# Half of w_out loaded in bf16 through GpSimd's DMA queue, and the PSUM copy of the mLSTM sums as a VectorE stage of its own

## The chip, the cores and the metric

The kernel runs on all 8 cores of one Trainium2 chip. A core has five engines that run their own instruction lists in parallel: TensorE (PE, matmuls into PSUM), VectorE (DVE), ScalarE (ACT), GpSimd (POOL, here an issuer of DMAs) and SyncE (SP, also an issuer). They wait for one another by semaphores. The time is that of the slowest of the 8 cores, in microseconds on the device. The kernel before takes 1957.59 us, the median of 3 runs (1956.55 to 1963.69). The difference that a measurement of it can tell is about 0.5%, some 10 us.

## The reference, cut to what matters

One layer of a hybrid decoder, for a prompt of 4 x 4096 positions and a sample group of 128 single positions that share all weights:

```
x = x + 1/2 * SwiGLU_1(RMSNorm(x))                     (feed-forward, width 2816)
h = RMSNorm(x); cols = h @ w_in
mLSTM head group (4 heads x 128) | SWA head group (8 q heads x 64, 2 kv heads, window 128, sinks, QK-norm)
x = x + concat(mLSTM_out, SWA_out) @ w_out             (1024 x 1024)
x = x + 1/2 * SwiGLU_2(RMSNorm(x))
```

The mLSTM runs over chunks of 128 positions. In each chunk it needs, beside the numerator, three sums per head and position: the row sum of the weighted scores, the product of q with the normaliser n, and the update of n (`den` and `n_new` below).

```
scores = einsum('bthd,bshd->btsh', qj, kj) * exp(log_intra - m_t)
num = w_inter * einsum('bhvk,bthk->bthv', c, qj) + einsum('btsh,bshv->bthv', scores, vj)
den = w_inter * einsum('bhk,bthk->bth', n, qj) + sum(scores, axis=2)
h = num / maximum(abs(den), exp(-m_t));  h = rmsnorm(h) * out_gain * sigmoid(o)
c_new, n_new = decay * c + k-v products, decay * n + einsum('bsh,bshk->bhk', w_end, kj)
```

The first 512 rows of `w_out` meet the mLSTM output, whose gain `mlstm_out_norm` the kernel multiplies into them; the last 512 rows meet the attention output and are used as they are.

## The kernel before, in words

Two cores share one prompt. Each core runs 43 slots of 128 rows through a feed-forward network in seven passes (`SIZES = [8, 8, 6, 5, 5, 5, 6]`), and 32 chunks of 128 rows through the mixer. Passes 0 to 2 are the first feed-forward for most slots, passes 3 to 6 mostly the second. Chunks 0 to 10 of the mixer only carry the mLSTM state; chunks 11 to 31 (`FULL = 11`) are full. Chunks 11 to 15 are worked in the time of pass 2, chunks 16 to 31 in passes 3 to 5, so mixer pieces and feed-forward pieces stand between one another on every engine. Pass 6 is feed-forward alone. The sample group's 16 rows per core are worked in the time of passes 0 to 2, in buffers that the mixer needs later.

The order of the instructions on each engine is not written by hand. A planner (`Plan`) is given each stage with an engine, an estimated duration, the stages it waits for and, for a PE stage, the stage that reads its PSUM bank and so frees it (`reader`). It plays these through and notes the order in which each engine would start them. There are eight PSUM banks; at most four may be held by feed-forward stages and at most four by the rest. The program then emits each engine's list in that order, with true semaphore waits. An engine never overtakes: what stands behind a waiting instruction waits too. So a changed stage changes the order of everything that the planner placed after it.

`w_out` cannot be loaded at the start, since its place in SBUF (`woutv`, `sb_wout` in the rows) serves the sample group as workspace. When that group's attention output is there (the stages `s_OT`, `s_yTs`, `s_yTm`, `s_kv`), eight pieces of 128 x 1024 float32 are loaded by SP (`stage` 8 to 15, line 747) into three buffers (`wst`), and ACT turns each into bf16 in place (`fold` 8 to 15, lines 1352 to 1357), the first four with the gain. The three buffers lie in a region (`sb_mix` in the rows) that a full mixer chunk uses for q, k^T, the decay matrix and others. So in chunk 11 the ACT stages `q`, `kT`, `D`, `qa` and `o` wait for `fold` 15, and a mixer PSUM bank stays held by each PE result that they have not read.

GpSimd's list holds the weights of the feed-forward (`wgu` line 900, `wd` line 909; a ring of six buffers, float32 in memory, cast to bf16 by the DMA) and the indirect loads of mixer inputs (`ml`, line 935) and of later feed-forward inputs (`xl`, line 921).

Names of lines in the rows: L987 and L994 are the gate and up matmuls of the feed-forward, L1004 the down projection, L956 and L962 the projections of the mixer (L962 is q), L1024 its gates, L1121 to L1123 the matmuls of the stage `sm` (the three sums), L1186 the output projection. L1338 to L1342 are ACT's sigmoid of the feed-forward, in three steps. L1797 is VectorE's copy of the 12 columns of sums out of PSUM, the first of the ten small operations of the DVE stage `sm`; L1423 is ACT's read of q. L1604 is VectorE's helper for any two-operand operation.

## Time and profile before

| | before |
|---|---|
| median of 3 runs | 1957.59 us (1956.55 to 1963.69) |
| the profiled execution, its own time | 1958.87 us |
| its span, slowest core (core 3) | 1957.3 us |
| spans of the 8 cores | 1944.8 to 1957.3 us |
| mean granted TensorE clock of core 3 | 0.991 |
| PE busy | 1855.2 us, 95% |
| PE weight loads | 1077.9 us, 55% |
| DVE busy | 1285.0 us, 66% |
| ACT busy | 1058.0 us, 54% |
| POOL busy | 172.5 us, 9% |

Busy time of an engine is the time in which it executes something; the rest is idle. An idle time of PE matters where the chain of work that ended last runs through PE, and it does for 74% of the span. The span begins at the first instruction and ends with the last; the profiled execution's own time is 1.6 us more than its span.

### The profile page before, as it was taken

Reading aid. Unit: us, or ns where it says so; the run is one execution under the profiler, and the core shown is the slowest. Engines: PE = TensorE matmul, PEld = TensorE weight load, DVE = VectorE, ACT = ScalarE, POOL = GpSimd, SP = SyncE. Lnnn points to the kernel's source line nnn. Section 1 sums busy time; section 2 is a strip of 40 time slices with the busy share of each in tenths; the row PEclk is TensorE's granted clock in tenths of the full one; section 3 lists DMA queues with packets and bytes.
Section 4 is the critical chain, followed back from the end, with each engine's and each line's share of the span. In section 5 each row is a group of like instructions: output and inputs, shape, how many; then the busy total and the mean of one; then the engine's idle time right before and its main releaser. Section 6 shows DMA issues by size and latency. Waiting matters only on the chain.

```text
span 1957.3 us, 44830 instructions; the slowest of 8 cores (1944.8 to 1957.3 us)
## 1 busy us (share of the span) xinstructions
PE 1855.2 (95%) x12829; PEld 1077.9 (55%) x12829; DVE 1285.0 (66%) x3238; ACT 1058.0 (54%) x2328; POOL 172.5 (9%) x270
## 2 busy tenths in 40 slices
PE   4999998998999999999999999999999999999998
PEld 3556554443345565655665655665655565555554
DVE  4442357877975777785687776677765777755444
ACT  5531146432246675765766766766755676564333
POOL 1001000000000100101110101100001000011110
PEclk9999999998998999999999999999999999999999
DMA  9855485355478653535543636642558254376554
GB/s 225 217 120 92 71 206 110 87 98 109 102 159 216 173 109 88 139 67 138 123 97 67 120 67 152 129 89 64 109 108 192 47 130 92 79 149 135 81 93 119
DMA packets 90642, 233.35 MB, mean 119 GB/s; under 512 B 8660, under 2 KB 30472, under 8 KB 89192
## 3 DMA queue, kind: packets, MB, share of 16 engines
q0 software_dynamic: 48048, 137.56, 40.1%
q1 hardware_dynamic: 42360, 92.93, 14.2%
q8 instruction: 116, 1.90, 0.4%
q14 instruction: 118, 0.97, 0.2%
HBM read 313.41 MB, written 45.65 MB: 183 GB/s over the span
## 4 chain that ended last, share of the span: by engine, by line
PE 74%; DVE 13%; issue 5%; ACT 4%; DMA 3%; DVEq 1%; ACTq 0%; SPq 0%; POOL 0%; POOLq 0%
PE ps L1004 19%; PE ps L987 17%; PE ps L994 16%; PE ps L956 8%; PE ps L1186 3%; PE ps L962 2%; DVE sb_xr L1653 1%; DVE sb_sg L1604 1%; DVE sb_scal L1604 1%; DVE sb_actb L1604 1%; DVE sb_scal L1867 1%; DVE ps L1604 1%; PE ps L1072 1%; DMA sb_xm<-y,sb_rowt 1%; DVE sb_mix L1604 1%
## 5 line engine op out<-in xcount | busy, mean ns | idle before, releaser
L987 PE MATMUL ps<-sb_hT,sb_ring 128*128 128x320 bf16 (+5 forms) x2640 | 472.9, 322 | 20.0 <-DVE sb_sg L1604 11.9
L994 PE MATMUL ps<-sb_hT,sb_ring 128*128 128x320 bf16 (+5 forms) x2640 | 472.6, 322 | 14.0 <-DVE sb_actb L1604 6.6
L1004 PE MATMUL ps<-sb_ring,sb_actb 128*128 128x512 bf16 (+1 forms) x1980 | 452.3, 380 | 12.5 <-DVE sb_actb L1604 9.7
L987 PEld LDWEIGHTS ps<-sb_hT,sb_ring 128*128 128x128 bf16 x2640 | 252.4, 98 | 177.9 <-issue 32.3
L994 PEld LDWEIGHTS ps<-sb_hT,sb_ring 128*128 128x128 bf16 x2640 | 252.2, 98 | 169.1 <-issue 24.9
L1338 ACT ACTIVATE sb_sg<-ps 128x320 f32<-128x320 f32 (+5 forms) x276 | 132.6, 480 | 336.4 <-PE ps L987 235.2
L1004 PEld LDWEIGHTS ps<-sb_ring,sb_actb 128*128 128x128 bf16 (+1 forms) x1980 | 186.2, 98 | 230.3 <-issue 24.3
L1653 DVE SCALAR_TENSOR_TENSOR sb_xr<-ps,sb_xr 128x512 f32<-128x512 f32 x344 | 231.1, 686 | 91.7 <-PE ps L1004 87.8
L1604 DVE TENSOR_TENSOR sb_actb<-sb_sg,ps 128x320 bf16<-128x320 f32 (+4 forms) x330 | 177.1, 537 | 136.1 <-PE ps L994 99.6
L1604 DVE TENSOR_TENSOR sb_sg<-sb_sg,ps 128x320 f32<-128x320 f32 (+5 forms) x276 | 148.3, 538 | 139.1 <-ACT sb_sg L1342 136.0
L956 PE MATMUL ps<-sb_win,sb_mix 128*128 128x512 bf16 (+1 forms) x1024 | 220.4, 361 | 2.3 <-DVE sb_mix L1604 0.8
L1340 ACT ACTIVATE sb_sg<-sb_sg 128x320 f32<-128x320 f32 (+5 forms) x276 | 141.9, 514 | 26.2 <-ACT sb_sg L1338 1.1
L1342 ACT ACTIVATE sb_sg<-sb_sg 128x320 f32<-128x320 f32 (+5 forms) x276 | 141.9, 514 | 25.9 <-ACT sb_sg L1340 0.7
L956 PEld LDWEIGHTS ps<-sb_win,sb_mix 128*128 128x128 bf16 x1024 | 95.4, 98 | 94.9 <-issue 5.5
L900 POOL DMA_DIRECT2D sb_ring<-wgu x110 | 60.1, 550 | 855.9 <-PE ps L994 403.1
L1336 ACT ACTIVATE sb_sg<-ps 128x352 f32<-128x352 f32 (+1 forms) x54 | 24.8, 459 | 120.4 <-PE ps L987 119.6
L1519 ACT ACTIVATE sb_mix<-ps,sb_scal 128x256 bf16<-128x256 f32 x168 | 84.2, 551 | 0.0
L1186 PE MATMUL ps<-sb_wout,sb_mix 128*128 128x512 bf16 x336 | 76.4, 379 | 0.4 <-ACT sb_mix L1529 0.4
L1526 ACT ACTIVATE sb_mix<-ps 128x512 bf16<-128x512 bf16 x84 | 49.7, 592 | 41.2 <-PE ps L1160 40.9
L1624 DVE SCALAR_TENSOR_TENSOR sb_hn<-sb_xr,sb_statF,sb_gain 128x1024 bf16<-128x1024 f32 x43 | 55.0, 1280 | 18.8 <-ACT sb_statF L1322 18.6
L1604 DVE TENSOR_TENSOR sb_scal<-sb_scal 128x2 f32<-128x2 f32 (+2 forms) x296 | 46.0, 161 | 30.9 <-ACT sb_scal L1508 1.7
L1604 DVE TENSOR_TENSOR ps<-ps,sb_swamb 128x512 f32<-128x512 f32 x84 | 58.3, 694 | 11.7 <-PE ps L1152 4.2
(280 smaller groups left out, 2057.8 us busy)
## 6 DMA issues: line engine op xcount, KB each, us to landing
sb_ring<-wgu POOLq DMA_DIRECT2D x110, 512.0 KB, 6.9
sb_ring<-wd POOLq DMA_DIRECT2D x55, 512.0 KB, 7.0
sb_ring<-wgux POOLq DMA_DIRECT2D x44, 512.0 KB, 6.2
y<-sb_xr SPq DMA_DIRECT2D x43, 512.0 KB, 5.1
sb_mix<-win SPq DMA_DIRECT2D x8, 1426.0 KB, 14.7
sb_xr<-xin SPq DMA_DIRECT2D x22, 512.0 KB, 14.5
sb_ring<-wdx POOLq DMA_DIRECT2D x22, 512.0 KB, 7.3
x<-sb_xm SPq DMA_DIRECT2D x14, 512.0 KB, 2.7
```

Source lines behind the costliest of these rows:

```text
L900: e.dma_start(out=ring[:, n % RING, :], in_=by_pass(p, wgu1_d, wgux_d, wgu2_d)[j]).then_inc(d_w[n % RING].sem, 16)
L956: m = e.matmul(psb[bk][:, 0:n], hTr[:, dc, :], winv[:, dc, c0:c0 + n], start=dc == 0, stop=dc == 7)
L987: m = e.matmul(ps[:, 0:w], wgu(p, j)[:, 0, dc, :], hTv(p)[:, dc, t0:t0 + w], start=dc == 0, stop=dc == 7)
L994: m = e.matmul(ps[:, 0:w], wgu(p, j)[:, 1, dc, :], hTv(p)[:, dc, t0:t0 + w], start=dc == 0, stop=dc == 7)
L1004: m = e.matmul(ps[0:nt, :], actv[:, jl, i * 128:i * 128 + nt], wd(p, gi, jl)[:, half * 512:(half + 1) * 512], start=jl == 0, stop=jl == nj ...
L1186: m = e.matmul(ps[:, :], yTt[:, fc, :], woutv[:, fc, half * 512:(half + 1) * 512], start=fc == 0, stop=fc == 7)
L1338: e.activation(sg[:, s2, 0:w], ps[:, 0:w], AF.Exp, scale=-1.0).then_inc(*act.up())
L1340: e.activation(sg[:, s2, 0:w], sg[:, s2, 0:w], AF.Ln, bias=1.0).then_inc(*act.up())
L1342: e.activation(sg[:, s2, 0:w], sg[:, s2, 0:w], AF.Exp, scale=-1.0).then_inc(*act.up('sg', p, j, t_))
L1519: a = e.activation(Pb[:, g_, :], pb[:, g_ * 256:(g_ + 1) * 256], AF.Exp, bias=negm[:, hd:hd + 1], scale=rq[:, hd:hd + 1])
L1604: return e.tensor_tensor(*a)
L1653: e.scalar_tensor_tensor(xh, ps[0:rows(p, i), :], 0.5, xh, ALU.mult, ALU.add).then_inc(*dve.up('acc', p, gi, i, half))
```

## The change: what it does

Three things.

1. `fold` and `stage` 12 to 15 are gone. In their place GpSimd issues four DMAs (`wol` 4 to 7) that read float32 rows 512 to 1023 of `w_out` and write them as bf16 straight into `woutv`, after the same four conditions that SP's `stage` 8 waits for. They complete on a semaphore of their own, for which PE waits in the output projection of chunk 11.
2. What waited for `fold` 15 (five ACT stages of chunk 11 and the sample group's output projection) waits for `fold` 11.
3. The copy of the 12 sums out of PSUM becomes a DVE stage `smc`, which the planner can place ahead of the other nine operations of `sm`; it is now what frees the bank of the PE stage `sm`. The nine operations and their waits among themselves stay; the wait for ACT's exponentials (`ex`) stands ahead of them and no longer ahead of the copy.

```diff
-            m('ACT', 'q', 0.65, pe('q', c), c == FULL and act('fold', 15))
+            m('ACT', 'q', 0.65, pe('q', c), c == FULL and act('fold', 11))
...
-            m('PE', 'sm', 0.5, dve('S', c), dve('scal2', c), act('q', c), act('k', c), was(dve('sm', c - 1)), dve('upd', FULL - 1), was(dve('rms2', c - 1)), reader='DVE')
-            m('DVE', 'sm', 1.6, pe('sm', c))
+            m('PE', 'sm', 0.5, dve('S', c), dve('scal2', c), act('q', c), act('k', c), was(dve('sm', c - 1)), dve('upd', FULL - 1), was(dve('rms2', c - 1)), reader=dve('smc', c))
+            m('DVE', 'smc', 0.2, pe('sm', c), was(dve('sm', c - 1)))
+            m('DVE', 'sm', 1.4, dve('smc', c))
...
-            put('PE', ('wo', c, h), 1.75, act('yT', c), rank=r, reader='DVE')
+            put('PE', ('wo', c, h), 1.75, act('yT', c), *[('POOL', ('wol', fc)) for fc in range(4, 8) if c == FULL], rank=r, reader='DVE')
...
-        for k in range(8, 16):
+        for k in range(8, 12):
             SP(15.0, ('stage', k), act('fold', k - 3) if k > 10 else act('s_yTs'), dve('s_yTm'), sp('s_kv'))
             ACT(1.1, ('fold', k), sp('stage', k))
+        for fc in range(4, 8):
+            put('POOL', ('wol', fc), 1.2, pe('s_OT'), act('s_yTs'), dve('s_yTm'), sp('s_kv'), lands=15.0)
...
+            elif it[0] == 'wol':
+
+                fc = it[1]
+                e.wait_ge(*pe.at('s_OT'))
+                e.wait_ge(*act.at('s_yTs'))
+                e.wait_ge(*dve.at('s_yTm'))
+                e.wait_ge(*d_kv.at(2))
+                e.dma_start(out=woutv[:, fc, :], in_=wout_d[fc * 128:(fc + 1) * 128, :]).then_inc(d_wo.sem, 16)
...
                 e.wait_ge(*act.at('yT', c))
+                if c == FULL:
+                    e.wait_ge(*d_wo.at(4))
...
-                    if fc < 4:
-                        e.activation(woutv[:, fc, :], wst[fc % 3], AF.Copy, scale=gonc[:, fc:fc + 1]).then_inc(*act.up('fold', n))
-                    else:
-                        e.activation(woutv[:, fc, :], wst[fc % 3], AF.Copy).then_inc(*act.up('fold', n))
+                    e.activation(woutv[:, fc, :], wst[fc % 3], AF.Copy, scale=gonc[:, fc:fc + 1]).then_inc(*act.up('fold', n))
...
+            elif k == 'smc':
+                c = it[1]
+                e.wait_ge(*pe.at('sm', c))
+                own()
+                e.tensor_copy(smc, psb[BANK[('sm', c)]][:, 0:12]).then_inc(*dve.up('sm', c))
             elif k == 'sm':
                 c = it[1]
                 sc = SC[c % 2]
-                e.wait_ge(*pe.at('sm', c))
                 e.wait_ge(*act.at('ex', c))
-                own()
-                e.tensor_copy(smc, ps[:, 0:12]).then_inc(*dve.up('sm', c))
```

Since the planner places everything anew, the orders change from chunk 11 on, in passes 2 to 5. Line numbers of the changed kernel are higher by 3 on GpSimd, by 11 on PE, by 10 to 13 on ACT and by 8 to 12 on VectorE.

ScalarE's list where chunk 11 begins. `sb_wout<-sb_mix` are the folds, `sb_sg` the feed-forward's sigmoid, L1423 (L1433 in the changed kernel) the read of q. Before:

```order
L1355 ACTIVATE sb_wout<-sb_mix,sb_gonc 128x1024
L1397 ACTIVATE sb_mix<-ps 128x512
L1357 ACTIVATE sb_wout<-sb_mix 128x1024
L1386 ACTIVATE sb_mix<-ps,sb_scal 4x128
L1388 ACTIVATE sb_mix<-sb_mix 4x128
L1463 ACTIVATE sb_mix<-ps 128x128
L1338 ACTIVATE sb_sg<-ps 128x384
L1340 ACTIVATE sb_sg<-sb_sg 128x384
L1342 ACTIVATE sb_sg<-sb_sg 128x384
L1357 ACTIVATE sb_wout<-sb_mix 128x1024
```

The same place in the changed kernel, from the last fold on:

```order
L1367 ACTIVATE sb_wout<-sb_mix,sb_gonc 128x1024
L1433 ACTIVATE sb_mix<-ps 128x512
L1407 ACTIVATE sb_mix<-ps 128x512
L1396 ACTIVATE sb_mix<-ps,sb_scal 4x128
L1398 ACTIVATE sb_mix<-sb_mix 4x128
L1473 ACTIVATE sb_mix<-ps 128x128
L1441 ACTIVATE sb_mix<-ps 128x512
L1351 ACTIVATE sb_sg<-ps 128x384
L1353 ACTIVATE sb_sg<-sb_sg 128x384
L1355 ACTIVATE sb_sg<-sb_sg 128x384
L1481 ACTIVATE sb_mix<-ps 128x2x4x64
```

The read of q follows the fourth fold at once, ahead of the read of k; before it stood behind four more folds and five sigmoids of the feed-forward.

TensorE's list around the decay matrix of chunk 11 (L1072 and L1073; L1083 and L1084 in the changed kernel). Before, it is followed by gate and up tiles of the feed-forward alone:

```order
L1058 MATMUL ps<-sb_identf,sb_mix 128x4 x2
L987 MATMUL ps<-sb_hT,sb_ring 128x384 x8
L994 MATMUL ps<-sb_hT,sb_ring 128x384 x8
L1072 MATMUL ps<-sb_mix,sb_identf 128x128 x4
L1073 MATMUL ps<-sb_maskb,sb_identb 128x512
L987 MATMUL ps<-sb_hT,sb_ring 128x384 x8
L994 MATMUL ps<-sb_hT,sb_ring 128x384 x8
L987 MATMUL ps<-sb_hT,sb_ring 128x384 x8
L994 MATMUL ps<-sb_hT,sb_ring 128x384 x8
L987 MATMUL ps<-sb_hT,sb_ring 128x384 x8
L994 MATMUL ps<-sb_hT,sb_ring 128x384 x8
```

In the changed kernel:

```order
L1069 MATMUL ps<-sb_identf,sb_mix 128x4 x2
L967 MATMUL ps<-sb_win,sb_mix 128x512 x8
L1028 MATMUL ps<-sb_identb,sb_mix 128x128 x8
L1083 MATMUL ps<-sb_mix,sb_identf 128x128 x4
L1084 MATMUL ps<-sb_maskb,sb_identb 128x512
L1096 MATMUL ps<-sb_identb,sb_mix 128x128 x4
L1005 MATMUL ps<-sb_hT,sb_ring 128x384 x8
L1112 MATMUL ps<-sb_mix 128x128 x4
L1151 MATMUL ps<-sb_mix 128x128 x4
L998 MATMUL ps<-sb_hT,sb_ring 128x384 x8
L1005 MATMUL ps<-sb_hT,sb_ring 128x384 x8
L1035 MATMUL ps<-sb_mix,sb_win 36x128 x8
```

The output gate (L967), the transposes of chunk 12's input (L1028), those of the attention queries (L1096) and chunk 12's gates (L1035) now stand there, with single feed-forward tiles between.

GpSimd's list in the time when the sample group ends, before and then changed:

```order
L909 DMA sb_ring<-wd 128x2x1024 x2
L935 DMA sb_xm<-y,sb_rowt 128x1024
L900 DMA sb_ring<-wgu 128x2048 x2
L935 DMA sb_xm<-y,sb_rowt 128x1024
L900 DMA sb_ring<-wgu 128x2048 x2
```

```order
L912 DMA sb_ring<-wd 128x2x1024 x2
L938 DMA sb_xm<-y,sb_rowt 128x1024
L903 DMA sb_ring<-wgu 128x2048
L947 DMA sb_wout<-wout 128x1024 x4
L903 DMA sb_ring<-wgu 128x2048
L938 DMA sb_xm<-y,sb_rowt 128x1024
L903 DMA sb_ring<-wgu 128x2048 x2
```

The four new DMAs stand between two weight loads, ahead of the load of chunk 12's input.

## Rows read from the trace of the kernel before

**Rows 1.** The page: busy time of the engines, and the chain that ended last.
```profile
PE 1855.2 (95%) x12829; PEld 1077.9 (55%) x12829; DVE 1285.0 (66%) x3238; ACT 1058.0 (54%) x2328; POOL 172.5 (9%) x270
PE 74%; DVE 13%; issue 5%; ACT 4%; DMA 3%; DVEq 1%; ACTq 0%; SPq 0%; POOL 0%; POOLq 0%
```

**Rows 2.** Busy time in two stretches: from:to, length, each engine busy (instructions), clock, DMA.
```profile
640.00:960.00 320.00, 309.68 (x2316) 184.23 (x2313) 226.43 (x629) 208.85 (x472) 32.34 (x46) 1.00 0.53 125
960.00:1800.00 840.00, 804.27 (x6249) 503.18 (x6250) 606.27 (x1671) 538.73 (x1274) 78.59 (x119) 1.00 0.50 106
```

**Rows 3.** The same in stretches of 40 us: PE, PEld, DVE, ACT, POOL, clock, DMA share.
```profile
640.00:680.00 40.00, 40.00 (x285) 23.36 (x283) 29.27 (x83) 23.63 (x52) 4.70 (x7) 1.00 0.71 194
680.00:720.00 40.00, 39.73 (x298) 24.55 (x296) 25.17 (x68) 31.71 (x71) 3.24 (x5) 1.00 0.58 117
720.00:760.00 40.00, 38.83 (x275) 20.85 (x273) 32.62 (x100) 21.15 (x48) 2.41 (x4) 1.00 0.20 49
...
840.00:880.00 40.00, 37.81 (x287) 21.74 (x285) 32.55 (x91) 25.76 (x63) 4.04 (x6) 1.00 0.35 71
880.00:920.00 40.00, 38.36 (x256) 21.65 (x257) 25.19 (x57) 23.54 (x47) 3.74 (x5) 1.00 0.46 121
920.00:960.00 40.00, 37.70 (x301) 24.10 (x299) 22.51 (x58) 26.04 (x60) 6.73 (x10) 1.00 0.78 172
960.00:1000.00 40.00, 37.01 (x311) 23.43 (x312) 32.76 (x99) 26.73 (x67) 2.11 (x4) 1.00 0.27 47
1440.00:1480.00 40.00, 36.83 (x271) 24.17 (x270) 21.24 (x46) 24.35 (x53) 4.77 (x8) 1.00 0.65 132
```

**Rows 4.** ScalarE in order of time: start, duration, line [idle before, releaser].
```profile
655.85 1.15 ACT L1355 ACTIVATE sb_wout<-sb_mix,sb_gonc 128x1024 bf16<-128x1024 f32 x1
656.90 1.00 ACT L1379 ACTIVATE sb_mix<-ps 128x1024 bf16<-128x1024 bf16 x1
...
670.22 0.63 ACT L1496 ACTIVATE sb_mix<-sb_mix 128x512 bf16<-128x512 f32 x1 [6.35 <-DVE sb_mix L1831]
670.94 1.15 ACT L1355 ACTIVATE sb_wout<-sb_mix,sb_gonc 128x1024 bf16<-128x1024 f32 x1
...
694.76 0.58 ACT L1423 ACTIVATE sb_mix<-ps 128x512 bf16<-128x512 f32 x1
```

**Rows 5.** ScalarE's folds without gain: times of one, first and last start.
```profile
L1357 ACT ACTIVATE sb_wout<-sb_mix x4: 1056/1057/1057, 674.4 to 692.2; 128x1024 bf16<-128x1024 f32 x4
```

**Rows 6.** TensorE: chunk 11's gates in order of time, and its q projection.
```profile
659.42 0.62 PE L1024 MATMUL ps<-sb_mix,sb_win 128*36 128x128 bf16 x8
...
660.86 1.95 PE L962 MATMUL ps<-sb_mix,sb_win 128*128 128x128 bf16 x32
```

**Rows 7.** SyncE's first three loads of w_out: issues, and their landing.
```profile
L747 SPq DMA_DIRECT2D sb_mix<-wout x3: 328/423/1756, 638.9 to 639.7; - x3
...
DMA to landing us min/median/max: 12.7/14.1/15.6
```

**Rows 8.** The page's DMA queues: packets, MB, share of 16 engines.
```profile
q0 software_dynamic: 48048, 137.56, 40.1%
q1 hardware_dynamic: 42360, 92.93, 14.2%
```

**Rows 9.** GpSimd in order of time: start, duration, line [idle before, releaser].
```profile
637.68 0.95 POOL L900 DMA_DIRECT2D sb_ring<-wgu  x1 [19.96 <-PE ps L994]
640.76 0.54 POOL L900 DMA_DIRECT2D sb_ring<-wgu  x1 [2.12 <-PE ps L1132]
642.16 1.00 POOL L935 DMA_INDIRECT sb_xm<-y,sb_rowt  x1 [0.86 <-DVE sb_sg L1604]
```

**Rows 10.** VectorE's copy of the sums: one copy, and who waited for it.
```profile
L1797 DVE COPY sb_scal<-ps x21: 170/171/172, 703.0 to 1697.5; 128x12 f32<-128x12 f32 x21
...
PE ps L1151: 0.8, 1
PE ps L1109: 0.4, 1
```

More of the change, by code:

```diff
@@ L389, in mixer @@
         m('DVE', 'rms2', 0.2, act('rms2', c))
-        m('ACT', 'o', 2.0, pe('o', c), c == FULL and act('fold', 15))
+        m('ACT', 'o', 2.0, pe('o', c), c == FULL and act('fold', 11))
         m('PE', 'o', 1.75, act('hT', c), was(dve('ybm', c - 1)), reader='ACT')
@@ L1406, in _ @@
                 if c == FULL:
-                    e.wait_ge(*act.at('fold', 15))
+                    e.wait_ge(*act.at('fold', 11))
                 if c > FULL:
@@ L1418, in _ @@
                 if c == FULL:
-                    e.wait_ge(*act.at('fold', 15))
+                    e.wait_ge(*act.at('fold', 11))
                 if c > FULL:
```

18 lines of the change are left out of this document (9 added, 9 removed).

## The prediction, put down before the changed kernel ran

> **What bounds the kernel now.** I read the page first: PE is busy for 1855.2 of 1957.3 us and holds 74% of the chain that ended last, ACT 4% and DMA 3% [rows 1]. So an edit pays only where it removes matmuls or an idle time of PE. This one removes no matmul; idle times are all there is to win. Next I read busy time by stretches, to see how many of them lie behind the place of the change. From 640 to 960 us, where chunks 11 to 15 stand beside pass 2, PE is busy 309.68 of 320 us, so idle 10.3; from 960 to 1800 it is idle 840 - 804.27 = 35.7 [rows 2]. Together 46.0 us, in 29 stretches of 40 us, 1.6 each. Then I read the place itself in finer stretches: from 640 to 720 PE is idle 0.00 + 0.27 us [rows 3]. Where the folds stand, PE waits for nothing.
>
> **The folds that go.** Four folds of 1.057 us leave ACT, 4.2 us between 674.4 and 693.2 us [rows 5]. PE is idle 0.27 us in that whole time [rows 3], because the planner filled it with feed-forward tiles. Value: 0. It has no lower price than 0 and at most the 0.27.
>
> **The wait that moves from the eighth fold to the fourth.** Chunk 11's q projection ends at 660.86 + 1.95 = 662.8 us [rows 6] and ACT reads it at 694.76 [rows 4], so one of the four mixer banks is held for 32 us; k^T, the decay matrix and the attention queries hold the others after it. In the new order the read follows the fourth fold, which ends at 670.94 + 1.15 = 672.1 us [rows 4]. The head of chunk 11 thus moves forward by some 694.8 - 672.1 = 22.7 us. On PE it is again worth 0 by itself: PE worked all through the hold. What it does is change which tiles stand where (below).
>
> **The DMAs.** SP's four loads at 657 us and later go, and four of GpSimd's come at about 639 us, behind one weight load and ahead of the next. What a queue costs follows from its share: GpSimd's queue took 0.401 x 1957.3 = 785 us of all 16 engines for 137.56 MB, 5.7 us a MB; SP's took 0.142 x 1957.3 = 278 us for 92.93 MB, 3.0 us a MB [rows 8]. The new loads write 4 x 256 KB, 1.05 MB in bf16, so 6.0 us (the share is counted by bytes written, as with the weights, which are also cast); the old ones wrote 2.1 MB, 6.3 us. The sum is the same, but 6.0 us more fall into the stretch from 639 on, beside SP's first three loads, which already took up to 15.6 us and so landed by 639.7 + 15.6 = 655.3 [rows 7]. The first fold starts at 655.85, and behind it in ACT's list stands the transpose copy of chunk 11, ending at 657.90 [rows 4], which PE's gates use at 659.42 [rows 6]. If SP's loads have to share with all the new ones, they land by 661.3, the fold starts 5.4 us late, and after the slack of 659.42 - 657.90 = 1.5 PE loses 3.9 us. If they don't, it loses 0. Bounds 0 and +3.9; nothing here excludes either end, and below 0 it can't go, since no transfer gets earlier there that PE waits for. I take +1: the stretch was already full of GpSimd's transfers, three issued between 637.68 and 642.16 [rows 9], and SP's loads had their part nonetheless. The weight load and the indirect load that stand behind the new ones are issued some 4 x 0.54 = 2.2 us late (the time of one issue in [rows 9]) and land up to 6 us later. The cover of the latter is ACT's idle time of 6.35 us before 670.22 [rows 4]; without it chunk 12's norm would hold up the third fold. Value: 0, at most +2.
>
> The trace shows a shared stretch, and its rows can't tell who gives way. By the Trainium skill, "DMA: Bandwidth & Descriptors", section "SWDGE vs HWDGE vs iDMA", each DMA engine takes turns between the queues of the two kinds of issuer, so SP's loads would hardly feel a longer list of GpSimd's; the term would be 0 instead of +1. The section "Rules for kernel authors" of that page speaks against a gain from the move itself: spreading DMAs over several issuers uses the same 16 engines and saves only the issuing engine's time; by that the DMA part of the edit is worth nothing, and with +1 I am a little more pessimistic still.
>
> **The copy as a stage of its own.** The 21 copies stay, 0.171 us each, no instruction is added. PE waited for the copy for 0.8 + 0.4 = 1.2 us in all [rows 10], and with the copy placed freely about half of it may go. On the other side the nine operations behind it can now be put off further, with the norm of the chunk's output behind them; no row shows a wait of PE that they would set, and the price is bounded by the same 1.2 us the other way. Bounds -1.2 and +1.2; I take -0.6.
>
> **The new order.** This is the large unknown term. Chunks 11 to 15 move forward, so the time from about 680 to 760 us gets dense in mixer stages, and the end of pass 2, about 840 to 920 us, thin. A dense pair of stretches in this trace is 920 to 1000, where chunks 16 and 17 start: idle 2.30 + 2.99 = 5.3 us. The pair 680 to 760 has 0.27 + 1.17 = 1.4. So +3.9. The pair 840 to 920 has 2.19 + 1.64 = 3.8; with few mixer stages it would be like 680 to 720, 0.27 each, so -3.3 [rows 3]. Sum +0.6. Chunk 16 can't start before pass 2's first slots are stored, and pass 2 has the same matmuls beside it as before, so the 20 us that chunks 11 to 15 gain are not handed on to passes 3 to 5: there the same tiles are shuffled, and I take their 35.7 us as they are. Bounds of this term for 640 to 960: all eight stretches like the best pair (0.14 each), 1.1 in place of 10.3, -9.2; all eight like 1440 to 1480, one of the worst (3.17), 25.4 in place of 10.3, +15.1 [rows 2, 3].
>
> **Sum.** 0 + 0 + 1 + 0 - 0.6 + 0.6 = +1.0 against the profiled execution's own 1958.9 (span 1957.3 and 1.6 around it), so 1959.9. The median of the runs is 1957.6, 1.3 below that execution, so the forecast in terms of a median is 1958.6; I put 1958.5.
>
> **Rivals.**
> - A, faster: the new order is the better one. With the held banks free, no stage of chunks 11 to 15 has to be squeezed in late, and pass 2's stretch loses its stalls: -9.2 (bound above), with the 1.2 us of waits for the copy -10.4: 1947. For it speaks that before, chunks 12 to 15 had to be done between 700 and 920 us, where idle times are 1.2 to 2.3 a stretch. Against it: chunks 16 to 30 never had such a hold, and their stretches are no better.
> - B, slower: PE runs into ACT. From 680 to 720 ACT was busy 31.71 of 40 us, the most of any of the stretches shown, although the mixer was thin there [rows 3]; in the new order q, k^T, query, gate and decay reads come close together with only single feed-forward tiles between, and each PE stage then waits for a bank that ACT has yet to read. Price: the eight stretches at 3.17 us, +15.1: 1973. It decides once the stalls of 640 to 960 reach 10.3 + 9.8 = 20.1 us, about 2.5 a stretch.
> - C: the new loads hold up the first fold by all of 5.4 us, PE loses 3.9 in place of 1 at 660 us: 1958.5 + 2.9 = 1961.4, no difference to be measured.
> - D: the change doesn't move chunk 11 as it says, because its stages next wait for something else (the load of the fourth piece into a reused buffer, the decay's scalars), and it starts less than 10 us earlier: then only the DMA term is left, 1958.6.
>
> **Chances.** Forecast 0.60, A 0.14, B 0.13, C 0.08, D 0.05. Half a percent (9.8 us: below 1947.8, above 1967.4) is about what a measurement can tell from no change. A gives the faster share, 0.14, with a little of the forecast's own spread 0.16; B the slower one, 0.13, with a little of it 0.14; the same 0.70. The range leaves out the outer half of A and most of B: 1947 to 1970.
>
> **What the profile of the changed kernel would show.** The four ACT folds without gain gone, and ACT's read of q at about 672 us in place of 694.8. The first fold at 656 us if the DMA term is 0, at up to 661 if C is right; GpSimd's four new issues in one row at 639 us. PE's idle time 680 to 760 us at about 5 us, 840 to 920 at about 1, 640 to 960 in all at 11. The output projection of chunk 11 some 10 to 20 us earlier than now, that of chunk 16 not. PE's idle time 960 to 1800 within a few us of 35.7. I am wrong if 640 to 960 has under 3 us or over 20 of idle time, if the time of passes 3 to 5 changes by more than 5 us (then the shuffle that I set to nothing is the result), or if the first fold is on time and the time differs all the same.

## The result: slower by 0.7%, above the range

The changed kernel takes 1972.78 us (median of 4 runs, 1969.84 to 1975.24), the kernel before 1959.28 beside it (1956.55 to 1963.69). The ratio is 1.0066 with a 95% interval of 1.0041 to 1.0092. The forecast was 1958.5 us, the range 1947 to 1970. It missed by 14 us and the range by 3. (Some executions on all eight cores are disturbed by the chip, one or both halves of it running at a lower clock; the ratios here and below leave them out, and only the profile of kv_copies_later is from such a one.)

The page of the changed kernel, on its slowest core (core 0, span 1968.3 us), first the busy times and then the chain that ended last; it answers to [rows 1]:

```profile
PE 1849.6 (94%) x12682; PEld 1079.8 (55%) x12829; DVE 1286.2 (65%) x3238; ACT 1052.9 (53%) x2324; POOL 174.6 (9%) x274
...
PE 74%; DVE 10%; ACT 7%; issue 5%; DMA 2%; DVEq 1%; ACTq 0%; SPq 0%
```

PE is still the bound, ACT has four operations and 5.1 us less to do, and the span is 11.0 us longer. PE's busy sum has to be read with care: of its 12829 matmuls 147 have no record in the trace of this core (12682 are there), and the time of a missing one looks idle. Core 6 lacks as many, and cores 2 and 4 lack 149 each in the trace of before. The two stretches of [rows 2], with the same columns, on core 0, and below on core 2 (span 1967.6 us), which ends as late and has all its records:

```profile
640.00:960.00 320.00, 307.07 (x2241) 182.41 (x2266) 222.50 (x611) 201.62 (x462) 32.83 (x47) 0.99 0.53 121
960.00:1800.00 840.00, 795.59 (x6158) 501.08 (x6228) 602.10 (x1670) 538.23 (x1276) 78.25 (x118) 0.99 0.50 106
```

```profile
640.00:960.00 320.00, 308.78 (x2281) 183.47 (x2280) 222.04 (x609) 201.99 (x462) 32.06 (x46) 0.99 0.54 121
960.00:1800.00 840.00, 799.65 (x6217) 499.54 (x6215) 602.07 (x1669) 539.07 (x1273) 79.06 (x119) 0.99 0.50 106
```

On core 0 PE seems idle 12.9 and 44.4 us, but 25 and 70 matmuls have no record there. On core 2 it is idle 11.2 and 40.4 us. Over the six cores that have all their records, the first stretch has 9.0 to 11.2 us idle (before, on six such cores, 9.3 to 10.3) and the second 36.1 to 40.4 (before 34.9 to 35.8), in the mean 2.3 us more than before. The granted clock, which read 1.00 in both, is now 0.99. How much the clock takes shows best over all cores. Of the changed kernel, span and mean granted clock:

```profile
core 0: 1968.3 us, clock 0.987
core 1: 1953.2 us, clock 0.993
...
die 0 (median of its cores): 1960.9 us, clock 0.990
die 1 (median of its cores): 1959.6 us, clock 0.990
```

And of the kernel before:

```profile
die 0 (median of its cores): 1950.5 us, clock 0.994
die 1 (median of its cores): 1948.6 us, clock 0.995
```

The mean of the eight spans went from 1949.9 to 1960.0 us, that of the eight clocks from 0.9943 to 0.9900. If PE had had work through all of it, the lost clock would be (1 - 0.9943) x 1950 = 11.1 us before and (1 - 0.9900) x 1960 = 19.6 now: up to 8.5 of the 10.1 us. Behind 640 us alone, half of the time at the lower clock is 1.1 us a core before and 8.7 now; with the 2.3 us of idle time that makes the 10.1 us, as far as such a sum can. So most of the loss is matmuls that run at half speed, and little is idle time. The time of the kernel is that of its slowest core; in this run the cores lie in two groups, near 1952 and near 1967.5. Which core is in which group changes from run to run.

### The profile page after: what moved, and what is told of

Its sections match the earlier page's. It is cut to its first block, busy times and chain, and to the rows that moved or that the text cites. A ratio compares the mean times of both kernels' runs of the same rounds, so it can differ in the third digit from the quotient of the medians.

```text
span 1968.3 us, 44685 instructions; the slowest of 8 cores (1949.8 to 1968.3 us)
## 1 busy us (share of the span) xinstructions
PE 1849.6 (94%) x12682; PEld 1079.8 (55%) x12829; DVE 1286.2 (65%) x3238; ACT 1052.9 (53%) x2324; POOL 174.6 (9%) x274
## 4 chain that ended last, share of the span: by engine, by line
PE 74%; DVE 10%; ACT 7%; issue 5%; DMA 2%; DVEq 1%; ACTq 0%; SPq 0%
PE ps L1015 18%; PE ps L998 17%; PE ps L1005 17%; PE ps L967 9%; PE ps L1199 3%; PE ps L973 2%; DVE sb_xr L1663 1%; DMA sb_wout<-sC 1%; ACT sb_sg L1351 1%; ACT sb_sg L1353 1%; DVE sb_sg L1614 1%; PE ps L1083 1%; DVE sb_scal L1879 1%; PE ps L1171 1%; DVE ps L1614 1%
## 5 line engine op out<-in xcount | busy, mean ns | idle before, releaser
L998 PE MATMUL ps<-sb_hT,sb_ring 128*128 128x320 bf16 (+5 forms) x2630 | 472.2, 323 | 19.9 <-DVE sb_sg L1614 9.6
L1005 PE MATMUL ps<-sb_hT,sb_ring 128*128 128x320 bf16 (+5 forms) x2634 | 470.6, 322 | 13.1 <-DVE sb_wout L1614 8.7
L1015 PE MATMUL ps<-sb_ring,sb_actb 128*128 128x512 bf16 (+1 forms) x1922 | 442.2, 381 | 16.7 <-DVE sb_actb L1614 7.4
L998 PEld LDWEIGHTS ps<-sb_hT,sb_ring 128*128 128x128 bf16 x2640 | 252.2, 99 | 175.1 <-issue 30.4
L1005 PEld LDWEIGHTS ps<-sb_hT,sb_ring 128*128 128x128 bf16 x2640 | 253.0, 98 | 166.0 <-issue 22.2
L967 PE MATMUL ps<-sb_win,sb_mix 128*128 128x512 bf16 (+1 forms) x965 | 211.7, 363 | 7.9 <-issue 2.6
L967 PEld LDWEIGHTS ps<-sb_win,sb_mix 128*128 128x128 bf16 x1024 | 96.4, 98 | 96.7 <-issue 7.6
L1199 PE MATMUL ps<-sb_wout,sb_mix 128*128 128x512 bf16 x322 | 73.9, 379 | 0.7
L912 POOL DMA_DIRECT2D sb_ring<-wd x55 | 39.5, 720 | 313.1 <-PE ps L1005 222.6
```

The costliest lines, as they stand in the source:

```text
L967: m = e.matmul(psb[bk][:, 0:n], hTr[:, dc, :], winv[:, dc, c0:c0 + n], start=dc == 0, stop=dc == 7)
L998: m = e.matmul(ps[:, 0:w], wgu(p, j)[:, 0, dc, :], hTv(p)[:, dc, t0:t0 + w], start=dc == 0, stop=dc == 7)
L1005: m = e.matmul(ps[:, 0:w], wgu(p, j)[:, 1, dc, :], hTv(p)[:, dc, t0:t0 + w], start=dc == 0, stop=dc == 7)
L1015: m = e.matmul(ps[0:nt, :], actv[:, jl, i * 128:i * 128 + nt], wd(p, gi, jl)[:, half * 512:(half + 1) * 512], start=jl == 0, stop=jl == nj ...
L1199: m = e.matmul(ps[:, :], yTt[:, fc, :], woutv[:, fc, half * 512:(half + 1) * 512], start=fc == 0, stop=fc == 7)
```

## What happened where the change was made

ScalarE in order of time, start and duration (L1367 is the fold, L1433 the read of q; [rows 4] and [rows 5] are the same place before):

```profile
654.54 1.15 ACT L1367 ACTIVATE sb_wout<-sb_mix,sb_gonc 128x1024 bf16<-128x1024 f32 x1
...
673.59 1.15 ACT L1367 ACTIVATE sb_wout<-sb_mix,sb_gonc 128x1024 bf16<-128x1024 f32 x1
674.83 0.60 ACT L1433 ACTIVATE sb_mix<-ps 128x512 bf16<-128x512 f32 x1
```

The first fold starts at 654.54 (655.85 before) with no idle time ahead of it, so SyncE's loads were not held up. The read of q follows the fourth fold, at 674.8 and not at 694.8. GpSimd at that time, with [rows 9] before:

```profile
636.37 0.95 POOL L903 DMA_DIRECT2D sb_ring<-wgu  x1 [19.66 <-PE ps L1005]
638.08 1.88 POOL L947 DMA_DIRECT2D sb_wout<-wout  x3 [0.75 <-ACT sb_sg L1351]
640.41 0.53 POOL L947 DMA_DIRECT2D sb_wout<-wout  x1 [0.46 <-DVE sb_scal L1834]
640.94 0.54 POOL L903 DMA_DIRECT2D sb_ring<-wgu  x1
642.31 0.99 POOL L938 DMA_INDIRECT sb_xm<-y,sb_rowt  x1 [0.84 <-issue]
```

The four loads stand there as forecast; the indirect load behind them is issued at 642.31, against 642.16 before. VectorE's copy of the sums (L1805), the operations of one line and who waited for them, answers to [rows 10]:

```profile
L1805 DVE COPY sb_scal<-ps x21: 170/171/171, 703.6 to 1706.8; 128x12 f32<-128x12 f32 x21
...
PE ps L1180: 0.2, 1
```

PE's 1.2 us of waits for the copy are 0.2 now. One cost stands beside these. The indirect load (L938) brings chunk 12's input. Before, it landed 9.3 to 11.2 us after its issue on every core; behind the four new DMAs it takes 14.8 to 17.9 us on the four cores where it can be read. On cores 0, 2 and 5 chunk 12's norm (L1378) waits for it at the head of ScalarE's list for 2.3 to 3.8 us. The third fold stands behind the norm, and the mLSTM's small matmuls (L1143) wait on PE for that fold, 2.0, 2.2 and 0.75 us. Core 2, ScalarE, TensorE and a window:

```profile
659.54 1.06 ACT L1378 ACTIVATE sb_mix<-sb_xm 128x1024 bf16<-128x1024 f32 x1 [3.81 <-DMA sb_xm<-y,sb_rowt]
663.95 0.24 PE L1143 MATMUL ps<-sb_sc,sb_mix 128*128 128x1 bf16 x4 [2.23 <-ACT sb_wout L1367]
665.00:670.00 5.00, 5.00 (x20) 2.14 (x19) 3.46 (x10) 0.00 (x0) 0.00 (x0) 0.66 0.05 19
```

On cores 0 and 2 the granted clock falls for 3.4 us behind that wait. Before, no core has either wait. It is the loads that make it and not the new order: held_order (below), which has the loads and the order of before, shows it too, here on its core 5:

```profile
656.73 1.06 ACT L1375 ACTIVATE sb_mix<-sb_xm 128x1024 bf16<-128x1024 f32 x1 [2.91 <-DMA sb_xm<-y,sb_rowt]
661.13 0.24 PE L1140 MATMUL ps<-sb_sc,sb_mix 128*128 128x1 bf16 x4 [1.33 <-ACT sb_wout L1364]
```

To follow the order, I read the end of each chunk's output projection (L1186, then L1199) on core 1. Chunk 11: 745 before, 732 now. Chunk 15: 908 and 887. Chunk 16: 1000 and 1004. Chunk 17: 1046 and 1056. Chunk 31: 1730 and 1737. So chunks 11 to 15 moved forward by 13 to 26 us, chunk 16 has none of it, and at chunk 17 the changed kernel is 10 us late.

## Where the time went in passes 3 to 5

TensorE of core 0 near 1040 us in order of time; in brackets the idle time ahead of it and what ended it (L1096 attention queries, L1180 `pv`, L1112 `qC`, L1132 `sm`, L998 and L1005 gate and up tiles):

```profile
1038.08 1.25 PE L1005 MATMUL ps<-sb_hT,sb_ring 128*128 128x320 bf16 x8
1039.37 0.38 PE L1096 MATMUL ps<-sb_identb,sb_mix 128*128 128x128 bf16 x4
1041.72 0.19 PE L1180 MATMUL ps<-sb_mix 128*128 128x65 bf16 x1 [1.97 <-ACT sb_sg L1353]
...
1043.18 0.58 PE L1112 MATMUL ps<-sb_mix 128*128 128x128 bf16 x4 [1.17 <-DVE sb_scal L1614]
1044.42 0.16 PE L1132 MATMUL ps<-sb_onesb,sb_mix 128*128 128x1 bf16 x1 [0.66 <-ACT sb_scal L1493]
...
1044.74 2.29 PE L998 MATMUL ps<-sb_hT,sb_ring 128*128 128x320 bf16 x8
```

The new list of PE has four short stages of the mixer behind one another here, with no tile of the feed-forward between (`g` and `u` are gate and up tiles; the others are mixer stages with the number of their chunk):

```
before, chunk 18: pv 17,2  qC 18  g  S 18  PT 17,3  u  upd 18  o 18  g  num 18  u  qaT 18  sm 18
changed:          sc 17,3  S 18  u  qaT 18  pv 17,2  qC 18  sm 18  g  upd 18  num 18  PT 17,3  o 18
```

Of these four, each of the last three waits 0.7 to 2.0 us, 3.8 in all; I call such a row of waits a cluster. The same place in windows of 5 us (columns as in [rows 3]):

```profile
1040.00:1045.00 5.00, 1.45 (x22) 1.03 (x23) 4.13 (x11) 3.86 (x11) 0.40 (x1) 0.77 0.64 105
1045.00:1050.00 5.00, 4.78 (x25) 3.09 (x25) 4.04 (x18) 1.86 (x4) 0.00 (x0) 0.54 0.02 5
```

Before, on its slowest core (core 3):

```profile
1040.00:1045.00 5.00, 4.44 (x44) 3.17 (x43) 3.58 (x17) 4.25 (x10) 0.00 (x0) 1.00 0.56 105
```

PE is busy 1.45 of 5 us, the granted clock falls to 1.2 GHz, and the gate tile behind takes 2.29 us instead of 1.25. This fall stands on all eight cores (3 or 7 us long), one near 1285 us on seven, and in the kernel before there is none between 640 and 1500 us on any core. There PE's emptiest 5 us still held 2.9 us of work. (There are later ones near 1560 us in both kernels, on four cores before and on five now.) The Trainium skill, "TensorE: Matmul & The Clock Gate", section "Part 1: The HAM clock gate (the "warmup" mystery)", says that the clock follows how busy the array has been and has two levels only; the trace agrees: its records of the granted clock hold 1.2 and 2.4 GHz and nothing between, and 2.29 is 1.83 times 1.25.

Four cores, those that end near 1967.5 (0, 2, 5 and 6), have a third place. On core 2, in windows, then ScalarE and TensorE:

```profile
1605.00:1610.00 5.00, 5.00 (x41) 2.83 (x40) 4.41 (x11) 2.07 (x5) 0.00 (x0) 1.00 1.33 555
...
1615.00:1620.00 5.00, 0.43 (x2) 0.00 (x0) 3.53 (x5) 4.34 (x13) 0.00 (x0) 0.75 0.01 2
1620.00:1625.00 5.00, 4.62 (x21) 2.30 (x22) 3.57 (x9) 3.79 (x10) 0.00 (x0) 0.57 0.00 0
```

```profile
1614.00 1.06 ACT L1378 ACTIVATE sb_mix<-sb_xm 128x1024 bf16<-128x1024 f32 x1 [5.73 <-DMA sb_xm<-y,sb_rowt]
```

```profile
1620.38 0.58 PE L1171 MATMUL ps<-sb_identb,sb_mix 128*128 128x128 bf16 x4 [4.96 <-ACT sb_mix L1529]
```

The norm of chunk 29 waits at the head of ScalarE for its row load, issued at 1597.16, while SyncE's copies of the old caches (1 MB each, issued at 1599.34 and 1599.93) keep the DMA engines at a share of 1.33 (a transfer's time is counted in the window where it starts, so a share can pass 1). On core 1 the load is issued at 1589.59, and the norm starts at 1600.91 without a wait. There too the copies follow 2.3 us behind the load (1591.89), and the load lands in 6.2 us; so how close the copies follow is not what tells the two cores apart, and what does stays open.

## The experiments

Ratios are to the kernel before on the same chips; the mean span is that over the eight cores of the profiled run, so it is not moved by which core is slowest. It is that of one run: over the runs of one kernel it varies by some 3 to 6 us (copy_alone 1953.5 to 1959.1), and differences of that size in this column say nothing. An "order" here is each engine's list together with the PSUM banks that the planner gives out with it.

| kernel | ratio, 95% interval | mean span, mean clock |
|---|---|---|
| before | 1 | 1949.9, 0.9943 |
| the changed kernel | 1.0066 [1.0041, 1.0092] | 1960.0, 0.9900 |
| held_order | 1.0003 [0.9977, 1.0029] | 1951.3, 0.9934 |
| new_until_chunk15 | 1.0019 [1.0009, 1.0029] | 1952.6, 0.9938 |
| loads_alone | 1.0023 [1.0010, 1.0035] | 1952.5, 0.9922 |
| copy_alone | 1.0063 [1.0043, 1.0082] | 1953.5, 0.9902 |
| new_behind_chunk15 | 1.0072 [1.0051, 1.0093] | 1960.8, 0.9891 |
| estimate_nudged | 1.0053 [1.0036, 1.0070] | 1960.8, 0.9904 |
| kv_copies_later | 1.0072 [1.0056, 1.0088] | not compared |
| copy_alone_kv_later | 1.0048 [1.0033, 1.0062] | 1959.5, 0.9899 |
| new_pass3_alone | 1.0048 [1.0033, 1.0063] | 1956.7, 0.9921 |
| new_from_pass4 | 1.0077 [1.0057, 1.0096] | 1958.6, 0.9914 |
| changed_banks_oldest | 0.9967 [0.9956, 0.9977] | 1943.8, 0.9900 |
| held_banks_oldest | 0.9879 [0.9861, 0.9896] | 1928.4, 0.9941 |
| place1_filled | 1.0086 [1.0061, 1.0110] | 1959.4, 0.9904 |
| changed_banks_oldest_kv_later | 0.9978 [0.9966, 0.9990] | 1942.7, 0.9909 |
| before_banks_oldest | 0.9883 [0.9858, 0.9909] | 1925.9, 0.9945 |

**The change's parts with the order of before.** All loads, the copy and the moved waits of the change, but each engine's list taken from the old plan:

```diff
+    orders = plan_old()[0].orders      # the planner of before
+    # out: fold and stage 12 to 15; in: wol 4 to 7 on POOL, smc ahead of each sm on DVE
```

> All parts of the change, but every engine keeps the order of the kernel before: the four folds and their loads are left out of it, the four GpSimd loads stand where the change has them, the copy stands right ahead of the rest of its stage. Theory O (the new order costs the 13 us: three places behind chunk 15 where TensorE waits in a cluster and its clock falls): within 4 us of before, ratio 0.998 to 1.002, no core with a clock fall near 1040 or 1285 us. Rival L (the loads themselves, bunched at 639 us, cost it): slower by 6 us or more, with the first fold 3 us late or more.

Measured 1.0003. The loads and the copy cost at most 0.3% and bring at most as little; what costs is the order.

**Which part of the order.** The changed order up to the output projection of chunk 15 and that of before behind it, and the other way round:

```diff
+    joined(plan(), plan_held(), C1)     # new_until_chunk15
+    joined(plan_held(), plan(), C1)     # new_behind_chunk15
```

`plan_held()` is the list of held_order, C1 the cut behind the output projection of chunk 15.

> The changed kernel's order up to the output projection of chunk 15, the order of before behind it. Theory O: the clusters at 1040, 1285 and 1616 us are gone, within 5 us of before (1955 to 1964). Rival H (the dense head of chunks 11 to 15 is what costs): 8 us or more slower than before, as the whole change.

> The loads and the copy of the change, with the order of before up to the output projection of chunk 15 and the changed order behind it (passes 3 to 5). Theory N (the loss is made by the new order behind chunk 15): ratio to before 1.005 to 1.007, every core with a fall of TensorE's granted clock near 1035 and one near 1285 us and a stretch there in which TensorE is idle for over half of 5 us; the mean clock loss behind 640 us rises from 1.1 us of before to 7 or more. Rival E (the new order ahead of chunk 15 and what it leaves late are needed as well): ratio under 1.003 and no such falls.

1.0019 and 1.0072: the new order behind chunk 15 is enough for the whole loss, and its profile shows a clock fall near 1035 and one near 1280 us on all eight cores. The dense start of chunk 11 costs at most 0.3%.

**One edit alone, with its own plan.** The loads through GpSimd with the copy left inside `sm`; and the stage `smc` with all eight folds kept:

```diff
-            m('DVE', 'smc', 0.2, pe('sm', c), was(dve('sm', c - 1)))
-            m('DVE', 'sm', 1.4, dve('smc', c))
+            m('DVE', 'sm', 1.6, pe('sm', c))                # loads_alone
```

> The loads moved to GpSimd and planned anew, the copy left as the first operation of its stage. Theory O: its order behind chunk 15 is another one again, so its time says what this order is worth: 1950 to 1975, and it follows the count of places where TensorE is busy under 3 of 5 us (two in the kernel before behind 640 us, three more in the changed one). Rival L: slower by 6 us or more at unchanged count.

> The copy as a stage of its own, eight folds on ScalarE as before, planned anew. Theory O: 1950 to 1975 by its order, with the time following the clusters and clock falls. Rival S (the split itself delays the rest of the sums, and the norm behind them): slower by 5 us or more, with TensorE's or VectorE's waits on the rest of the stage longer than before.

1.0023 and 1.0063. The small edit, one DVE stage cut in two, costs nearly all, though it adds no instruction. It has the cluster near 1030 us. (The range that I had given both, 1950 to 1975 us, was too wide to test anything.)

**A control without any change of the work.** The kernel before, with one estimate of the planner changed:

```diff
-            m('DVE', 'sm', 1.6, pe('sm', c))
+            m('DVE', 'sm', 1.4, pe('sm', c))
```

> Control: the kernel before, with nothing changed but one number of the planner (the estimate for the stage with the sums, 1.6 to 1.4), so the same work in another order. Theory R (any reshuffle of this order moves the time by some tenths of a per cent, since the shown order of before has few clusters of waits): ratio between 1.001 and 1.008, with falls of the granted clock that before does not have. Rival I (orders are interchangeable, the change's own parts matter): ratio 0.9985 to 1.0015.

1.0053, with the same instructions in the same number. TensorE of its core 3 near 1040 us:

```profile
1038.33 0.19 PE L1169 MATMUL ps<-sb_mix 128*128 128x65 bf16 x1 [1.56 <-DVE sb_mix L1604]
...
1039.78 0.58 PE L1101 MATMUL ps<-sb_mix 128*128 128x128 bf16 x4 [1.17 <-DVE sb_scal L1604]
1041.03 0.16 PE L1121 MATMUL ps<-sb_onesb,sb_mix 128*128 128x1 bf16 x1 [0.66 <-DVE sb_sg L1604]
```

It is the cluster of the changed kernel: `pv`, `qC`, `sm` in a row, with nearly the same waits. So the copy's stage costs nothing as an instruction; a shorter estimate for `sm` brings the planner to another order. I tried four orders from a new plan of the whole, and each was slower than that of before, by 0.2 to 0.7%. This doesn't show that every one would be.

**The loss by passes.** The changed order only from chunk 15 to the end of pass 3, and only from pass 4 on:

```diff
+    joined(joined(plan_held(), plan(), C1), plan_held(), C2)   # new_pass3_alone
+    joined(plan_held(), plan(), C2)                            # new_from_pass4
```

C2 is the cut behind the last down tile of pass 3.

> Loads and copy of the change; the changed order only from behind the output projection of chunk 15 to the last down tile of pass 3 (about 890 to 1050 us), the order of before ahead of it and behind it. It has the place near 1035 us (qaT, pv, qC and sm in a row on TensorE) and not those near 1285 and 1616. Theory P (the loss is the sum over places of a cluster of waits with the fall of the clock behind it): ratio to before 1.002 to 1.004, a fall near 1035 on every core, none near 1285. Rival Q (only what stands behind pass 3 costs): ratio under 1.0015.

> Loads and copy of the change; the order of before up to the last down tile of pass 3, the changed order behind it. It has the places near 1285 and, on late cores, 1616, and not that near 1035. Theory P: ratio 1.003 to 1.005, and this ratio and that of new_pass3_alone, each less 1, add up to about the 0.007 of the new order behind chunk 15. Rival Q: ratio 1.006 to 1.008.

Theory P missed both ratios, and rival Q hit only the second. The places are where they were foretold (a fall near 1040 on all cores in the first and none in the second, near 1280 the other way round), but 1.0048 and 1.0077 add up to 1.0125, not to 1.0072. In mean spans over all runs, each against the kernel before beside it, held_order is 1.1 us longer, new_pass3_alone 6.9, new_from_pass4 9.4 and new_behind_chunk15 10.7: beyond held_order the two parts cost 5.8 and 8.3 us and the whole 9.6. Neither theory fits: each part of the new order costs, and the two costs don't add up. Why they don't stays open.

**The stall near 1616 us.** The changed kernel, then copy_alone, then changed_banks_oldest (below), each with SyncE's two cache copies behind the store of chunk 30:

```diff
+    sp = planned[0].orders['SP']
+    sp.remove(('kvold',))
+    sp.insert(sp.index(('mst', 30)) + 1, ('kvold',))
```

> The changed kernel with one difference: the two copies of the old caches (sk<-cK, sv<-cV) stand on SyncE's queue behind the store of chunk 30 instead of at 1599 us. Theory C (on late cores the row load of chunk 29 shares the DMA engines with these copies, hn of chunk 29 waits for it at the head of ScalarE, TensorE stalls near 1616 us and drops to 1.2 GHz; this sets the slowest core): the stall near 1616 goes, the slow cores end 5 to 10 us earlier, ratio to before 1.002 to 1.004 instead of 1.0066. Rival D (the slow cores are late for what happens before, and only show it there): ratio stays at 1.005 to 1.007.

> The copy as its own stage with all eight plain copies of w_out kept and its own new order (copy_alone, ratio 1.0063), with the copies of the old caches behind the store of chunk 30. Theory C: the stall of the slow cores near 1606 us goes, ratio 0.998 to 1.002, since without clock loss this order's mean span was 1935 us against 1939 of before. Rival D: ratio stays over 1.005.

> The changed order with the oldest free bank (changed_banks_oldest, ratio 0.9967, in whose profile the cores with the stall near 1600 us ended at 1945 to 1956 and those without at 1932 to 1935) and with the copies of the old caches on SyncE's queue behind the store of chunk 30. Theory C2 (the stall near 1600 sets the slowest core): no core with TensorE busy under 1 of 5 us near 1600, all cores within 10 us of 1935, ratio 0.990 to 0.994. Rival D2 (late cores are late in any case, or the copies cost as much behind): ratio 0.995 to 0.998.

The stall went in all three, and the time stayed: 1.0072 for 1.0066, 1.0048 for 1.0063, 0.9978 for 0.9967. No pair of intervals is apart, so the ratios that theories C and C2 gave were missed. The copies have a price in the new place too: PE waits there for the weights of pass 5's last tiles, 3.3 to 5.1 us on each core of changed_banks_oldest_kv_later and not at all in the changed kernel. Its core 1:

```profile
1719.35 0.59 PE L1016 MATMUL ps<-sb_ring,sb_actb 128*128 128x512 bf16 x2 [0.91 <-DMA sb_ring<-wd]
1722.46 3.83 PE L1016 MATMUL ps<-sb_ring,sb_actb 128*128 128x512 bf16 x17 [2.52 <-DMA sb_ring<-wd]
```

So the copies are needed for the stall, but the forecast that the kernel gets faster without it fell, since their cost moved to another place and there to every core. What the stall is worth by itself, these runs don't tell. The lag of the late cores is older than the stall. At the first fold it is 7.5 us in the mean, at the end of chunk 11 9.8 (740 to 742 against 729 to 734 us), behind the stall, at chunk 31, 14.7. The kernel before has two such groups as well, with 6.4 us between them at the first fold, 6.4 at chunk 11 (750 to 752 against 744 to 746) and 7.1 at chunk 31. So the change adds some 2 us of lag at its first place, where the late row load holds up the fold, and some 5 at the stall.

**Keeping TensorE busy through the first wait.** Eight matmuls into the bank of `qaT`, which `qaT` then overwrites:

```diff
+                if c == 18:
+                    for _ in range(8):
+                        e.matmul(ps[:, :], identb[:, :], winv[:, 0, 0:512], start=True, stop=True)
                 for p_ in range(4):
```

> The changed kernel with eight added matmuls of 128x512 (about 1.7 us at 2.4 GHz, into qaT's own bank, overwritten by qaT) ahead of the transposes of qaT of chunk 18, where TensorE would otherwise stand idle for 1.97 us behind qaT. Theory K (the fall of the clock follows the idle stretch): TensorE busy 2.5 to 3 of 5 us near 1035, the fall there gone or cut from 7 to 3 us on most cores, the first gate tile behind it 1.25 us again instead of 2.29, everything behind about 2 to 3 us earlier on each core; ratio 1.003 to 1.006. Rival W (the fall comes from elsewhere): the fall and the 2.29 us stay, everything 0 to 2 us later, ratio 1.006 to 1.008.

TensorE of core 1 at that place:

```profile
1028.09 1.89 PE L1097 MATMUL ps<-sb_win,sb_identb 128*128 128x512 bf16 x8
1029.81 0.39 PE L1099 MATMUL ps<-sb_identb,sb_mix 128*128 128x128 bf16 x4
1030.45 0.19 PE L1183 MATMUL ps<-sb_mix 128*128 128x65 bf16 x1 [0.25 <-ACT sb_sg L1356]
...
1031.93 0.38 PE L1115 MATMUL ps<-sb_mix 128*128 128x128 bf16 x4 [1.20 <-ACT sb_mix L1532]
...
1033.44 1.25 PE L998 MATMUL ps<-sb_hT,sb_ring 128*128 128x320 bf16 x8
```

The useless work costs nothing, since `pv` comes no later for it (2.4 us behind the last gate or up tile in both kernels), PE is busy 2.7 of 5 us, and the gate tile takes 1.25 us. The fall is gone on five cores and 3 us long on three. In the mean of the cores chunk 16's output projection, ahead of the place, ends 0.8 us earlier than in the changed kernel, chunk 17's, behind it, 2.8 us. So the first theory holds for the clock: idle time costs again behind itself, here about 2 us for some 4 us of waits. The time was not better for it, 1.0086 (three runs). In the profile seven cores and not four have the stall near 1610 us, and at chunk 31 the gain is down to 1.0 us. The ratio that I had expected, 1.003 to 1.006, was wrong.

**Which PSUM bank a stage gets.** At the cluster `pv` takes the bank that `S` used just before, `sm` that of `pv`, `qC` that of `qa`: the planner gives the lowest-numbered bank that it believes free, so the same few are handed on at once. My theory is that a reader that is later than estimated then holds PE. The next kernels take the bank that has been free longest. No engine's list changes by an instruction:

```diff
-                    self.bank[key[1]] = banks[0]
+                    b = min(banks, key=lambda b: self.end[held[b]] if held[b] else -1.0)
+                    self.bank[key[1]] = b
```

> The changed kernel, every engine's order word for word the same, with one difference: the planner gives a TensorE stage the PSUM bank that has been free longest by its estimates, not the lowest-numbered free one (near 1030 us pv takes the bank that S left just before and sm the one that pv left). Theory B (the waits of the clusters are waits for a bank whose reader ends later on the chip than in the estimate): the cluster near 1035 us shrinks, TensorE is busy over 2.5 of 5 us there, no fall of the clock on most cores, ratio 0.998 to 1.003 instead of 1.0066. Rival O (the waits are for operands, since a reader that is late also feeds the next stage): TensorE busy 1.0 to 1.5 of 5 us as before, ratio 1.005 to 1.008.

> Loads and copy of the change in the order of before (held_order, ratio 1.0003), with the bank that has been free longest. Theory B: bank waits all over the program get shorter, ratio 0.993 to 0.998, faster than both kernels. Rival O: 0.999 to 1.002.

> The kernel before, folds and copy as they were, every engine's order the same, with only the bank rule changed to the one that has been free longest. If the loads and the copy of the change are worth nothing even then (as held_order 1.0003 says of the old bank rule): ratio 0.986 to 0.990, as held_banks_oldest (0.9879). If bank waits had hidden their worth: ratio 0.990 to 0.994, above held_banks_oldest.

1643 of the 1895 PE stages of the changed kernel get another bank. The changed kernel goes from 1.0066 to 0.9967, the order of before with the change's parts from 1.0003 to 0.9879 (1937.21 us), and the kernel before itself to 0.9883 (1936.63 us). The last two beat both kernels of the case by 1.2% and 1.8%, and are equal to one another (I had expected 0.993 at best for the first): with the other bank rule too, the loads and the copy are worth nothing that can be measured. Where it comes from, by the waits of the gate and up tiles on core 1, before and then with the oldest bank (busy us, mean ns of one | idle before it and its releasers):

```profile
L994 PE MATMUL ps<-sb_hT,sb_ring 128*128 128x320 bf16 x1056 | 165.1, 299 | 6.6 <-DVE sb_actb L1604 4.7 <-DVE sb_sg L1604 1.6 <-DVE sb_xr L1653 0.2
L987 PE MATMUL ps<-sb_hT,sb_ring 128*128 128x320 bf16 x1056 | 165.0, 299 | 9.2 <-DVE sb_sg L1604 6.8 <-ACT sb_hT L1327 1.6 <-DVE sb_mix L1604 0.5
```

```profile
L995 PE MATMUL ps<-sb_hT,sb_ring 128*128 128x320 bf16 x1056 | 165.1, 299 | 3.7 <-DVE sb_actb L1605 2.8 <-DVE sb_sg L1605 0.8
L988 PE MATMUL ps<-sb_hT,sb_ring 128*128 128x320 bf16 x1056 | 165.1, 299 | 4.8 <-DVE sb_sg L1605 3.6 <-ACT sb_hT L1328 1.0
```

The matmuls are the same, 299 ns each; the waits ahead of them fall from 15.8 to 8.5 us. They are short and all over: counted on core 1, PE stands still 133 times before, 77.4 us in all, and 90 times with the oldest bank, 67.3 us. The core's span went from 1946.7 to 1929.0, by 17.7 us, so idle time is 10.1 of it. The rest is PE's busy time, which went from 1849.0 to 1840.8 us with the same matmuls; no run here says what made it shorter. That the rule is worth 1.2% is measured; that it works by waits for banks alone is not shown.

At the cluster itself I was wrong. Core 5 of changed_banks_oldest:

```profile
1019.34 0.22 PE L1181 MATMUL ps<-sb_mix 128*128 128x65 bf16 x1 [1.97 <-ACT sb_sg L1354]
...
1020.79 0.58 PE L1113 MATMUL ps<-sb_mix 128*128 128x128 bf16 x4 [1.08 <-DVE sb_scal L1615]
```

The waits are as long as before, PE is busy 1.0 to 1.4 us in its emptiest 5 us, and the fall stays on all cores. (The ratio, 0.9967, lies below what either theory gave.) There the rule changed nothing: by the planner's estimates no free bank had been free for longer, so `pv` still gets that of `S` and `sm` that of `pv`. Whether `pv` waits for the bank or for its operand is not told apart. The loss from order is no smaller with the new rule (0.9967 against 0.9879) than with the old one.

## Why the prediction was wrong, by its own steps

- **The folds that go: 0.** Right: held_order has them gone and measures 1.0003.
- **The wait moved from the eighth fold to the fourth: 0 by itself.** Right. The read of q came at 674.8 us (foretold 672).
- **The DMA term: +1, bounds 0 and +3.9.** For the first fold the lower bound was right: 654.54, not held up, and rival C fell. The row load of chunk 12 was put at 0, at most +2, by a wrong reading: the 6.35 us of ACT's idle time ahead of 670.22 stand behind the third fold, and chunk 12's norm stands ahead of it, so they cover nothing. The load came 4 to 7 us later than before, the norm held up the third fold, and PE lost 0.75 to 2.2 us on three of eight cores, with a fall of the clock behind it on two. That is the very path that the prediction names; its price is within the bounds and too small to tell in held_order's ratio.
- **The copy as a stage: -0.6.** As a wait, right in size: 1.2 us became 0.2. As an edit of the planner's input it was the costly one, and the prediction looked only at the waits for the copy itself.
- **The new order, 640 to 960 us: +0.6.** The sum was about right: idle 9.0 to 11.2 us on the cores with all their records for a forecast of about 11, and new_until_chunk15 costs 0.1 to 0.3%. The two parts that it was made of were not: from 680 to 760 us PE is idle 1.5 to 2.2 us for a forecast of 5, from 840 to 920 2.6 to 3.7 for a forecast of 1. That they cancel is luck. Rival D fell, since chunk 11 came 13 us earlier. Rival B had its price, 1973, at the measured time, and was wrong: it decides from 20.1 us of idle time in this stretch, and there were 11.2 at most. Rival A, faster, fell with it.
- **The new order, passes 3 to 5: "I take their 35.7 us as they are".** This is the step that failed. Idle time there rose by only 2.3 us in the mean (36.1 to 40.4 for 34.9 to 35.8), which is near what was said of it. But behind 640 us the lower clock cost up to 7.6 us more in the mean of the cores (half of the time spent at it, 8.7 us against 1.1), and the prediction counted idle time alone. The argument was that the same tiles are only shuffled, and so cost the same. The control shows what a shuffle alone does: +0.53%, 10.4 us in the mean span. The term had no bounds of its own; with the worst 40 us of [rows 3] (3.17 us idle) on all 21 stretches it would have had +30.9, and the range would have reached past the measured time. The prediction did name this as the place by which it would fall.
- **The clock** was in no term. [rows 2] and [rows 3] show 1.00 everywhere, but over 840 us that still hides two falls of 3.4 us on this very core, at 1505 and 1563 us. It says that the order of before seldom lets PE rest for long behind 640 us, not that another order won't. This and the term above are one failure: a matmul's time was taken as fixed, and PE's time as busy plus idle.

## What to carry to other kernels

Where a planner sets the order, an edit of its input moves everything behind it, and the price of that has to be an own term with bounds: run the old kernel with one estimate changed by a tenth, and see what a shuffle alone does before an effect of some tenths of a per cent is put down to an edit. To judge the edit, hold the order still. When stages share a small pool of buffers, give out the one that has been free longest and not the first free one: here that was worth 1.2% with not one instruction moved.
